# Mixture-of-keys layer: three latent blocks through the dense expert products and one gathered

**Profile.** How to read it: one execution, slowest core, us unless ns; L and a number is a source line. 1 busy time by engine, 2 the same in 40 slices (tenths; PEclk the granted TensorE clock), 3 DMA queues, 4 the chain that set the end, 5 groups by cost and what they waited for, 6 DMA issues and landing times.

```text
span 2367.6 us, 19474 instructions
## 1 busy us (share of the span) xinstructions
PE 1987.9 (84%) x6686; PEld 1156.1 (49%) x6686; DVE 1488.5 (63%) x2945; ACT 363.4 (15%) x889; POOL 889.6 (38%) x816
## 2 busy tenths in 40 slices
PE   4999898667887999868899999988886787877884
PEld 2445654223743444335556666555554454545552
DVE  1322523664157588987765788866775677776778
ACT  3101222101112121136660000000000000000000
POOL 1000000001002656665620245664564566655653
PEclk7999998889898999988899999999998898998898
DMA  8345111003615888889976799999999999999995
GB/s 307 111 142 204 67 36 36 0 0 120 221 54 196 319 314 291 295 310 344 356 269 263 279 389 385 359 408 408 408 409 411 408 408 408 410 408 406 404 410 217
DMA packets 193616, 662.48 MB, mean 280 GB/s; under 512 B 16239, under 2 KB 32826, under 8 KB 183856
## 3 DMA queue, kind: packets, MB, share of 16 engines
q0 software_dynamic: 115392, 421.56, 47.1%
q1 hardware_dynamic: 78128, 239.69, 26.3%
HBM read 638.59 MB, written 22.59 MB: 279 GB/s over the span
## 4 chain that ended last, share of the span: by engine, by line
PE 30%; DMA 25%; DVE 9%; POOL 7%; issue 4%; ACT 2%; DVEq 0%; SPq 0%; POOLq 0%; ACTq 0%
DMA RA<-in_peer_v,RA 21%; POOL RA L730 6%; PE bank L1970 6%; PE bank L2047 6%; PE bank L2061 5%; PE bank L1688 4%; PE bank L2020 4%; DMA W<-in_peer_ut 2%; DVE RA L1506 2%; DMA RA<-in_peer_u,RA 2%; PE bank L1990 2%; PE bank L1942 1%; DVE TA L1618 1%; DVE W L1506 1%; DVE HA L1554 1%
## 5 line engine op out<-in xcount | busy, mean ns | idle before, releaser
L2061 PE MATMUL bank<-W,HA 128*128 128x512 f32 x1024 | 485.5, 630 | 113.1 <-DVE HA L1647 113.1
L2047 PE MATMUL bank<-RA,W 128*128 128x256 f32 x2048 | 466.5, 387 | 52.7 <-DMA W<-in_peer_ut 52.0
L2047 PEld LDWEIGHTS bank<-RA,W 128*128 128x128 f32 x2048 | 397.3, 195 | 139.4 <-DMA W<-in_peer_ut 65.3
L730 POOL DMA_INDIRECT RA<-in_peer_u,RA x256 | 297.9, 1164 | 342.7 <-DVE sml L1601 232.3
L1618 DVE SCALAR_TENSOR_TENSOR TA<-RA,row_gates,TA 128x1024 f32<-128x1024 f32 x254 | 326.6, 1286 | 141.7 <-DMA RA<-in_peer_v,RA 125.6
L2061 PEld LDWEIGHTS bank<-W,HA 128*128 128x128 f32 x1024 | 204.7, 202 | 361.3 <-issue 234.8
L1601 DVE CUSTOM_DVE_ANT_0 RA<-RA,HA 128x1024 f32<-128x1024 f32 x256 | 312.7, 1224 | 106.4 <-DMA RA<-in_peer_u,RA 105.0
L730 POOL DMA_INDIRECT RA<-in_peer_v,RA x256 | 276.9, 1082 | 199.9 <-DVE TA L1618 145.6
L1688 PE MATMUL bank<-W,HA 128*128 128x512 f32 x320 | 143.1, 603 | 6.7 <-ACT HA L778 5.2
L711 POOL DMA_INDIRECT RA<-in_peer_u,RA x86 | 97.6, 1135 | 56.0 <-DVE TA L1506 30.2
L2020 PE MATMUL bank<-RA,W 128*128 128x512 f32 x240 | 114.0, 592 | 0.0
(11 more groups left out here) (332 smaller groups left out, 2203.2 us busy)
## 6 DMA issues: line engine op xcount, KB each, us to landing
W<-in_peer_ut SPq DMA_DIRECT2D x64, 1024.0 KB, 12.8
W<-in_peer_v SPq DMA_DIRECT2D x64, 1024.0 KB, 9.5
W<-in_w_ada SPq DMA_DIRECT2D x12, 2048.0 KB, 12.9
W<-in_peer_wq SPq DMA_DIRECT2D x8, 2048.0 KB, 12.2
cells<-W SPq DMA_DIRECT2D x8, 2048.0 KB, 10.3
W<-in_w_in SPq DMA_DIRECT2D x7, 2048.0 KB, 8.0
W<-in_w_out SPq DMA_DIRECT2D x4, 2048.0 KB, 8.4
DA<-cells SPq DMA_DIRECT2D x8, 1024.0 KB, 24.5
```

Source lines behind the costliest of these rows:

```text
L730: g.indirect_dma_start(out=rows[n % RSLOTS], out_offset=None, in_=io["peer_u" if what == "dot" else "peer_v"], in_offset=bass.IndirectOffs ...
L2047: ins = MM(ps[:, a * ND * P:(a + 1) * ND * P], utile[(p + 2) % 3][:, a, k, :], h2T[:, k, 1 + NG:NB, :], start=(k == 0), stop=(k == KD - 1))
L2061: ins = MM(bank[2 * b + j][:, :], act_w[p % 2][:, a, b * P:(b + 1) * P], vtile[(p + 2) % 3][:, a, j * 512:(j + 1) * 512], start=(p == 0 an ...
```

**Old kernel.**

| what | before |
|---|---|
| time, median of 3 runs | 2365.95 us (2364.36 to 2369.42) |
| the profiled execution's own time, and its span | 2370.1 us, 2367.6 us |
| TensorE busy | 1987.9 us (84%) |
| VectorE busy | 1488.5 us (63%) |
| ScalarE busy | 363.4 us (15%) |
| GpSimd busy | 889.6 us (38%) |
| read from memory | 638.59 MB |
| mean granted TensorE clock | 0.918 |

**Computes.**

```python
def _peer(h, w_q, sub_keys, u_tab, v_tab):           # h: 640 tokens x 1024
    q = (hf @ w_q).reshape(T, 8, 2, 128)
    s = einsum('thpd,hpkd->thpk', q, sub_keys)       # 2 x 128 key scores a head
    v1, i1 = top_k(s[:, :, 0], 16); v2, i2 = top_k(s[:, :, 1], 16)
    cand = v1[..., :, None] + v2[..., None, :]       # 256 pairs a head
    top_s, pos = top_k(cand, 16)
    idx = the 128 expert numbers i1*128 + i2 of the token
    gates = softmax(top_s)
    u = take(u_tab, idx); a = gelu(einsum('td,tkd->tk', x, u))
    ve = take(v_tab, idx)
    return einsum('tk,tkd->td', gates * a, ve)
x = x + gt2 * _peer(h2, ...); y = rmsnorm(x, final_g)
```

**Patch.** One latent block instead of two is gathered, and three instead of two are dense. Routing of the dense blocks handles six score sets at a time instead of four, and has tiles of its own; the gathered block handles four of its eight heads at a time in two portions. The gate cells, now 96 groups, are built in a loop of their own behind the prompt's 128 rows. The dense loop steps over 128 single tiles of 128 experts instead of 64 pairs, with two PSUM banks for the first product and six for the accumulators. Rows of the gathered block begin at tile 8 and spread evenly to the end.

```diff
-NG = 2
-ND = 2
-ROWS = NG * P
+NG = 1
+ND = 3
+XROWS = 128
+XSTEPS = XROWS // 8
+ROWS = P - XROWS + P
+NCELL = ND * P // 4
...
+        def row_share(n):
+            return (ROWS + TOPK) * max(n - 8, 0) // (NKEYS - 8)
...
 # ScalarE
-                    for g in cells[len(cells) * k // PSTEP:len(cells) * (k + 1) // PSTEP]:
-                        hot_scaled(g)
-                        if g:
-                            cells_out(g - 1)
...
+            expert_exp(GATED, 4)
+            for j in range(3):
+                act.wait_ge(s["key_filled"], j + 1)
+                A.copy(keyT[j], bank[4 + j][:, 0:ND * P]).then_inc(s["key_ready"], 1)
+            for g in range(NCELL):
+                hot_scaled(g)
+                if g:
+                    cells_out(g - 1)
+            cells_out(NCELL - 1)
...
 # VectorE
-            for st in range(STEPS):
-                slices, cells = step_slices(st), list(step_cells(st))
+            for st in range(XSTEPS + 1):
+                slices = step_slices(st)
...
-                for g in cells[:len(cells) // 2]:
-                    hot_group(g)
...
+            dve.wait_ge(s["psum_ready"], 2 * XSTEPS)
+            dve.wait_ge(s["key_ready"], 3)
+            for g in range(NCELL):
+                hot_group(g)
...
 # TensorE
-                        for g in cells[len(cells) * k // PSTEP:len(cells) * (k + 1) // PSTEP]:
-                            cell_group(g)
...
+            for g in range(NCELL):
+                cell_group(g)
+            pe.wait_ge(s["psum_ready"], 2 * XSTEPS)
+            pe.wait_ge(s["stage_filled"], NCELL)
...
+            def before_gelu(n):
+                p, a = n // 2, n % 2
+                if a == 0:
+                    pe.wait_ge(utile_full[p % 3], 16 * (p // 3 + 1))
+                if n >= 2:
+                    pe.wait_ge(s["glu_ready"], n - 1)
+                for k in range(KD):
+                    ins = MM(bank[6 + n % 2][:, 0:ND * P], utile[(p + 2) % 3][:, a, k, :], h2T[:, k, 1 + NG:NB, :],
+                             start=(k == 0), stop=(k == KD - 1))
                 ins.then_inc(s["pre_filled"], 1)
...
+            for n in range(NKEYS):
+                p, a = n // 2, n % 2
+                if n + 2 < NKEYS:
+                    before_gelu(n + 2)
+                pe.wait_ge(s["act_ready"], n + 1)
+                if a == 0:
+                    pe.wait_ge(vtile_full[p % 3], 16 * (p // 3 + 1))
+                for b in range(ND):
+                    for j in range(2):
+                        ins = MM(bank[2 * b + j][:, :], act_w[n % 2][:, b * P:(b + 1) * P],
+                                 vtile[(p + 2) % 3][:, a, j * 512:(j + 1) * 512], start=(n == 0), stop=(n == NKEYS - 1))
                 ins.then_inc(s["v_used"], 1)
```

More of the change, by code:

```diff
@@ L52 @@
 GSPAN = 8
-STEPS = NKEYS // 8 + 1
-CELL_STEP = 10
-EXPERT_PAIR = (3, 9, 14, 19)
+EXPERT_PAIR = (3, 9)
+NCELL = ND * P // 4
 PROMPT_PAIR = 50
@@ L272, in build_trunk_layer @@
         qTl = [seg(TA, D + i * NLAT, NLAT) for i in range(2)]
[L273 to L287, removed]
+        sc = [seg(DA, i * 1536, 1536, "p (b h a n) -> p b h a n", b=ND, h=2, a=2) for i in range(2)]
@@ new lines, in build_trunk_layer, with route_tiles, quads @@
+        scg = seg(XF, 0, 2 * D, "p (j h a n) -> p j h a n", j=2, h=4, a=2)
+        def route_tiles(area, lo, onehot, cand, q):
+            at, taken = {}, lo
+            for name, n in (("topv", 32), ("topi", 32), ("topif", 32), ("pairv", 16), ("pairp", 16), ("posa", 16), ("posb", 16),
+                            ("posaf", 16), ("posbf", 16), ("sel0", 16), ("sel1", 16)):
+                at[name] = seg(area, taken, n * q)
+                taken += n * q
+            def quads(x):
+                return x.rearrange("p (q a k) -> p q a k", q=q, a=2)
+            return dict(q=q, topv=quads(at["topv"]), topi=quads(at["topi"]).bitcast(U32), topif=quads(at["topif"]),
+                        pairv=at["pairv"].rearrange("p (q k) -> p q k", q=q), pairp=at["pairp"].bitcast(U32),
+                        posa=at["posa"].bitcast(U32), posb=at["posb"].bitcast(U32), posaf=at["posaf"], posbf=at["posbf"],
+                        sel=[at["sel0"], at["sel1"]], gsum=seg(area, taken, 32), grec=seg(area, taken + 32, 32),
+                        onehot=onehot, cand=cand.rearrange("p (q i j) -> p q i j", q=q, i=16))
@@ L295, in build_trunk_layer @@
+        route_g = route_tiles(HA, 4 * D, seg(XF, 4096, D), seg(DA, 2 * D, D), 4)
         pdots = seg(TA, 5568, P)
@@ L302, in build_trunk_layer @@
         IDX = seg(RA, 13056, NG * P, "p (b n) -> p b n", b=NG).bitcast(U32)
[L303 to L306, removed]
+        GATED = seg(RA, 13184, ND * P, "p (b n) -> p b n", b=ND)
+        GATEG = seg(RA, 13568, NG * P, "p (b n) -> p b n", b=NG)
+        rowtile = [seg(RA, i * D, D) for i in range(9)] + [seg(RA, 14080, D)]
+        urow, vrow = rowtile[0::2], rowtile[1::2]
         utile = [seg(W, 4096 * i, 2 * D, "p (a k e) -> p a k e", a=2, k=KD) for i in range(3)]
@@ L309, in build_trunk_layer @@
         stage = [seg(W, 4096 * i, 4096, "p (i t) -> p i t", t=TCHUNK) for i in range(2)]
[L310 to L313, removed]
+        gtile = [seg(area, 3 * D, 3 * D, "p (c i t) -> p i c t", c=NCHUNK, i=GSPAN) for area in (DA, TA)]
+        glu = [seg(HA, 2 * D + ND * P * i, ND * P, "p (c t) -> p c t", c=NCHUNK) for i in range(3)]
+        act_w = [seg(HA, 3200 + ND * P * i, ND * P) for i in range(2)]
         hot1 = [seg(HA, 3 * D + 4 * P * i, 4 * P, "p (t n) -> p t n", t=4) for i in range(2)]
         hot2 = [seg(HA, 4 * D + 4 * P * i, 4 * P, "p (t n) -> p t n", t=4) for i in range(2)]
-        keyT = [seg(TA, D + 256 * i, ND * P) for i in range(3)]
+        keyT = [seg(TA, D + ND * P * i, ND * P) for i in range(3)]
         moe = seg(TA, 0, NB * D, "p (b d) -> p b d", b=NB)
@@ L320, in build_trunk_layer @@
         junku = seg(TA, 5 * D, D)
-        junkp = seg(HA, 3 * D, D)
+        junkp = seg(HA, 4 * D, D)
         diag = [seg(DA, 4096 + i * P, P) for i in range(DSLOTS)]
@@ L516, in row_place @@
         def row_place(n):
[L518 to L528, removed]
+            return (0, XROWS + n) if n < P - XROWS else (1, n - (P - XROWS))
+        def row_share(n):
+            return (ROWS + TOPK) * max(n - 8, 0) // (NKEYS - 8)
+        DENSE_ROWS = [(row_share(n), row_share(n + 1)) for n in range(NKEYS)]
         wtiles = [(io["w_ada"], n * 512) for n in range(4)]
@@ L603, in load_gtile @@
                                  "c q (i t) -> q c i t", i=GSPAN)).then_inc(gtile_full[r % 2], 16)
+            sp.wait_ge(s["pu_used"], XROWS)
+            sp.wait_ge(s["pv_used"], XROWS)
+            load_utile(0)
+            load_vtile(0)
             for c in range(NCHUNK):
@@ L700, in _ @@
             g.wait_ge(s["prompt_topk"], 1)
-            for i in range(NQ + 1):
+            for i in range(XSTEPS + 1):
                 if i == NQ // 2:
@@ L704, in _ @@
                 for k in range(PSTEP):
-                    if i < NQ:
+                    if i < XSTEPS:
                         n = i * PSTEP + k
@@ L720, in _ @@
                                              ).then_inc(pv_full[n % PSLOTS], 16)
+            g.wait_ge(s["prompt_topk"], 2)
+            g.wait_ge(s["pu_used"], XROWS)
+            g.wait_ge(s["s_read"], NQ)
             for what, n in row_steps(0, ROWS + TOPK):
                 rows = urow if what == "dot" else vrow
-                if what == "dot" and n % (2 * TOPK * 2) == 0:
-                    g.wait_ge(s["topk_done"], 5 + n // (4 * TOPK))
+                b, at = row_place(n)
+                if what == "dot" and b == 1 and at % (4 * TOPK) == 0:
+                    g.wait_ge(s["topk_done"], 5 + at // (4 * TOPK))
                 if n >= RSLOTS:
                     g.wait_ge(s["urow_used"] if what == "dot" else s["vrow_used"], n - RSLOTS + 1)
-                b, at = row_place(n)
+                numbers = IDXP[:, at // TOPK, at % TOPK:at % TOPK + 1] if b == 0 else IDX[:, 0, at:at + 1]
                 g.indirect_dma_start(out=rows[n % RSLOTS], out_offset=None, in_=io["peer_u" if what == "dot" else "peer_v"],
-                                     in_offset=bass.IndirectOffsetOnAxis(ap=IDX[:, b, at:at + 1], axis=0)
+                                     in_offset=bass.IndirectOffsetOnAxis(ap=numbers, axis=0)
                                      ).then_inc((urow_full if what == "dot" else vrow_full)[n % RSLOTS], 16)
@@ L945, in scores_out @@
                 j, hh, half = i // 4, i // 2 % 2, i % 2
+                if i == 4:
+                    act.wait_ge(s["prompt_pairs"], 2)
                 if i % 4 == 0 and j >= 2:
@@ L949, in scores_out @@
                 ps = bank[6 + i % 2][:, :].rearrange("p (b n) -> p b n", b=NL)
-                A.copy(scg[:, j, :, hh, half, :], ps[:, 0:NG, :])
+                A.copy(scg[:, i // 8, i // 2 % 4, half, :], ps[:, 0, :])
                 A.copy(sc[j % 2][:, :, hh, half, :], ps[:, NG:NL, :]).then_inc(s["s_read"], 1)
```

(190 more changed lines are left out.)

41 lines of the change are left out of this document (14 added, 27 removed).

**Predicted.** The prediction took the dense loop to pass from transfers to TensorE and get longer. From 2366 us, plus 232 loop, 240 cells, minus 66 prompt's steps, plus 15 routing, it reached 2787, with stalls 2800 us, range 2740 to 2865.

**After the run.** The edit cost 14.9% of the run time.

The changed kernel takes 2718.75 us (median of 4 runs, 2712.93 to 2720.58) against 2365.15 us; the ratio is 1.1488, 95% interval 1.1464 to 1.1513. It is slower, as forecast, but the time lies 21 us under the forecast range of 2740 to 2865 us and 81 us under the forecast of 2800 us.

A forecast was written before the change was run, and what follows sets the result against it.

The forecast's parts named there:

- The loop takes 1335 us, from 868 us of matmul time half as long again, plus 35 us for the start.: Dense loop: passes from transfers to TensorE; about 1300 us of columns plus 35 us start, 232 us more than before.
- A TensorE that never waits keeps the clock of 1.00.: Dense loop: TensorE without waits should keep its granted clock of 1.00, at 0.282 us a record.
- The prompt's last seven steps without cells take 145 us.: Prompt's rows before the loop: 20.5 us a step at 409 GB/s, 145 us instead of 211, so 66 us come back.
- Routing six score sets adds some 15 us.: Routing before the loop: six score sets instead of four cost VectorE some 15 us on the path.
- The cells in series take 240 us with the keys, 2.4 us a group.: Cells between prompt's rows and loop: 2.13 us of ScalarE plus handing over, 2.4 us; 96 groups and keys add 240 us.
- A further 13 us for stalls in the loop.: Dense loop: an allowance for stalls that raised the summed 2787 us to the forecast 2800 us.
- The way to the other side: the wide products cost TensorE no more than the narrow ones, and the loop stays with the transfers, 281 MB.: Dense loop: rival with 281 MB or 690 us of transfers, total about 2150 us; chance of a faster kernel 0.01.

**Why the prediction was right in direction and wrong in size.**

The main cause of the measured outcome is that the dense loop became TensorE's. It went from 1104.9 to 1325.5 us, 220.6 of the 349.7 us that the span grew. Before, the loop was held up by the transfers of 256 gathered rows at 409 GB/s; this is read from its trace, where gathered rows on their way make up 69% of the chain of work that ended last. In the changed kernel TensorE is busy in 200 of 200 us at a granted clock of 1.00 (2.4 GHz), with half as many columns again. Two runs show that TensorE now sets the loop: with the third block's matmuls left out the loop took 896 us and the whole 2289 us; with all but the first five gathers from each table left out the whole took 2717 us, no change. Fewer gathers bought nothing once TensorE had no gaps left.

- *The loop takes 1335 us, from 868 us of matmul time half as long again, plus 35 us for the start.* It took 1325.5 us, but the sum is that close because two errors nearly cancel. The matmul time was too short: TensorE was busy 1322 us in the loop, not 1302. The rate of 354 records in 100 us came from a stretch in which TensorE never waited, which was the right place, but the stretch was no whole number of the loop's steps. In the same trace a whole step, 32 records of the first product in 6.91 us and 16 of the second in 6.87 us, makes 882 us for the loop's 3072 records, and with the third block left out of the changed loop these same columns kept TensorE busy for 886 us. The start was too long: the first product with the v table did begin 19.3 us after the loop's first matmul, as the first gate tile came back, but TensorE did first products of the next tiles meanwhile, and it was idle for 3.4 us in the whole loop.
- *A TensorE that never waits keeps the clock of 1.00.* It did: 1.00, the 2.4 GHz level, in every stretch from 1400 to 2600 us, where 1200 of 1200 us were busy. In the kernel before, a stretch of the loop with TensorE busy 156 of 200 us had 0.90 in the mean.
- *The prompt's last seven steps without cells take 145 us.* They took 146 us from the routing's end to the last sum, but that is luck. The 145 us were seven steps' rows, 59 MB, at the dense loop's 409 GB/s; the transfers ran at 345 GB/s, and only 96 gathers, 50 MB, were left to issue. Some 7 us more went to the keys, which had been counted with the cells.
- *Routing six score sets adds some 15 us.* Too small: 30.3 us, and no row stood behind the 15. A reduction went from 1.22 to 1.75 us, and VectorE, which had slack before, lost it: from 800 to 950 us TensorE was busy 149 us and VectorE 119 us in the kernel before, and 137 us each in the changed one. This is read from the traces; no run tried it.
- *The cells in series take 240 us with the keys, 2.4 us a group.* This is the step that failed. They took 160.2 us and the keys 7 us, 1.65 us a group, 73 us less than forecast. The 2.4 us came from the sum of record lengths, four of 0.387 us and one of 0.585 us, plus an allowance for the handing over, which no row showed. But records of ScalarE overlap: the next starts 0.295 us after the last one. The handing over lay within ScalarE's time and added nothing: ScalarE stood idle ahead of the scalings for 2.2 us in all. With a fifth scaling in every group the kernel took 26.6 us more, 0.28 us a group, though that record shows 0.55 us. The kernel before had it in its trace: there too the copy started 1.17 us after four scalings, and the next work 0.46 us after the copy.
- *A further 13 us for stalls in the loop.* There were none: in 1200 us of it TensorE had no idle time.
- *The way to the other side: the wide products cost TensorE no more than the narrow ones, and the loop stays with the transfers, 281 MB.* It did not come. Sixteen records of the first product take 5.16 us with 384 columns and 3.45 us with 256, both at a granted clock of 1.00. The 281 MB were too few as well: 226 GB/s over 1325.5 us are 300 MB.

The forecast was 81 us too long: 73 us by the cells, 13 by the stalls and 11 by the loop, less the 15 us by which routing took longer, and small rests.

The page on ScalarE of the Trainium skill, "ScalarE: Activation LUTs", section "What ACT_TABLE_LOAD costs", gives an activation with immediate operands 186 ns and 0.833 ns an element, adds about 93 ns for each per-partition operand, and says that back-to-back ones overlap by about 93 ns. For 128 elements and one such operand that is 386 ns and a pace of 293 ns, an estimate from that page of the Trainium skill. The trace of the kernel before agrees, with 387 ns for a record and 295 ns between starts; in the loop of cells the pace is the same, but the record measures 499 ns.

That the cells lost their cover was seen rightly, but not how much of it was cover. The rows and cells together went from 214.1 to 313.9 us. With the cells put back among the prompt's rows the kernel took 2669 us, 49.6 us less than the changed kernel; the other half of the 99.8 us goes with 96 groups instead of 64. The Trainium skill's page "Perfetto Trace Analysis", section "Optimization Strategy", says that stretches with different busiest engines may gain from being interleaved. This run agrees: with ScalarE full in one stretch and transfers at a share of 0.92 in the other, interleaving them gave the 49.6 us.

**What to carry to other kernels.**

Moving work from an engine or queue that sets the pace to another pays only up to the point where the other has no gaps left; work out the receiver's time at its own unbroken rate, over whole steps of a loop in which it never waited, before moving a whole block. For an engine that overlaps its records, take the cost of one from the distance between starts in a stretch that is full, not from the record's length, and add nothing for the handing over while that engine stays full. When work is taken out from under other work, its price is what it takes alone less what it already cost there, and that can be tried by itself.

**What the hardware showed that was not expected.**

A ScalarE record can get longer while the pace stays: the same scaling showed 0.387 us among the prompt's rows, 0.499 us in the loop of cells and 0.528 us with a fifth one a group, always with about 0.295 us between the starts. The copy's record went from 0.585 to 0.676 us in the same way. The records grow little by little. At 1218 us, 9 us into the loop of cells and with ScalarE already fed without a pause, the four scalings of a group still show 1.28 us and the copy 0.57 us; at 1301 us they show 1.39 and 0.68 us, with 1.65 us from group to group both times. So a stream without a pause does not lengthen them at once, and what does was not tried.
